# A decoder trunk on eight cores: gate product moved behind the weighted exps, three output projections in the first attention unit, later norm sums, another order of the first loads

### Which function is being tuned?

```python
for l in range(DEPTH):                                   # DEPTH = 4, N_A = 2
    shift, scale, gate = split(c_act @ ada_w[l] + ada_b[l], 3)   # c_act = silu(c)
    h = modulate(rmsnorm(x, norm_g[l]), shift, scale)
    if l < N_A:      # u, z = split(h @ w_in); p = per group trailing mean over 2,4,8,16 of u, minus u
        y = pool_mixer(...)            # ((p @ w_group) * scale * silu(z)) @ w_out
    else:            # q, z = split(h @ w_in); window 128, sinks, position bias, 16 heads, 2 K/V heads
        y = swa_sink_mixer(...)        # (softmax(q k + bias, sink) v * silu(z)) @ w_out
    x = x + gate * y
return rmsnorm(x, final_g)             # K/V: one projection of the normed x after the pooling layers
```

### What was edited?

1. Attention, VectorE: the gate of a unit moves up behind the weighted exps of the next unit, ahead of the normalisations and scalings; for units 0, 3 and 7 it stays where it was (behind them). The residual adds move with their projections, and in blocks 1 to 7 the normalised inputs start in unit 1 instead of 0 (`H_LATE`).
2. Attention, TensorE: three output projections in unit 0, two of them ahead of the scores, then two each in units 1 and 2 and one in unit 3. The transposes of units 0 and 3 move behind the scores of the next unit.
3. Attention, norm sums of blocks 2 to 8: from the end of a block behind the weighted sum of unit 0 of the next block, and ScalarE's part with them, behind the exps of unit 1.
4. Chunks 24 to 47: five per item in items 2 to 6 (four in item 6) instead of four in items 2 to 7.
5. Start: u of item 0, half of the next merge, u of item 1, the other half, on TensorE and ScalarE. Chunk q lies in place 7 - q; the shift chunks are loaded and multiplied from q = 0 up. GpSimd's load for the second merge waits for the second half of token tile 1.

```diff
 def ada_chunks(n):
-    if 2 <= n <= 7:
-        first, many = 24 + 4 * (n - 2), 4
-        return list(range(first, first + many))
+    if 2 <= n <= 6:
+        return list(range(24 + 5 * (n - 2), min(48, 29 + 5 * (n - 2))))
...
             for g in (3, 2, 1, 0):
+                pe_u(pe, 0, g)
                 if g > 0:
                     pe_merge(pe, 0, g - 1, 0)
+                pe_u(pe, 1, g)
+                if g > 0:
                     pe_merge(pe, 0, g - 1, 1)
-                pe_u(pe, 0, g)
-                pe_u(pe, 1, g)
...
-                dve_mac(dve, SCALE + q, wzf[:, q * 1024:(q + 1) * 1024], "d_w%d" % q, SCALE + q)
+                dve_mac(dve, SCALE + q, wzf[:, (7 - q) * 1024:(8 - q) * 1024], "d_w%d" % q, SCALE + q)
...
                 s = SLOT[g]
+                if s == 1:
+                    pool.wait_ge("d_x11", 1)
...
-                pool.wait_ge("v_mac", SHIFT + 2 * g)
+                pool.wait_ge("v_mac", SHIFT + 7 - 2 * g)
...
-            for q in range(7, -1, -1):
+            for q in range(8):
                 sp.wait_ge("v_mac", SCALE + q)
-                sp.dma_start(out=wzf[:, q * 1024:(q + 1) * 1024], in_=adaT[SHIFT + q])
+                sp.dma_start(out=wzf[:, (7 - q) * 1024:(8 - q) * 1024], in_=adaT[SHIFT + q])
...
             for n in range(16):
                 for u in range(8):
+                    if u == 0:
+                        if n > 0:
+                            pe_out(pe, n - 1, 0)
+                            pe_out(pe, n - 1, 1)
+                        pe_scores(pe, n, 1)
+                        if n > 0:
+                            pe_out(pe, n - 1, 2)
+                        pe_pv(pe, n, 0)
+                        if 0 < n < 8:
+                            pe_bstats(pe, n + 1)
+                        continue
                     if u < 7:
                         pe_scores(pe, n, u + 1)
+                    if u in (1, 4):
+                        pe_tr(pe, n, u - 1)
                     if u == 4 and n == 7:
                         pe_bbias(pe, 3, 0)
-                    for half in range(2):
-                        if u < 4 and n > 0:
-                            pe_out(pe, n - 1, 2 * u + half)
-                        if u >= 4 and n < 15:
-                            pe_q(pe, n + 1, 2 * (u - 4) + half)
-                        if half == 0:
-                            pe_pv(pe, n, u)
-                            if u == 6 and n > 8:
-                                pe_bstats(pe, ("f", n - 1))
-                    pe_tr(pe, n, u)
+                    if u < 4 and n > 0:
+                        pe_out(pe, n - 1, 2 * u + 1)
+                    if u >= 4 and n < 15:
+                        pe_q(pe, n + 1, 2 * (u - 4))
+                    pe_pv(pe, n, u)
+                    if u == 6 and n > 8:
+                        pe_bstats(pe, ("f", n - 1))
+                    if u < 3 and n > 0:
+                        pe_out(pe, n - 1, 2 * u + 2)
+                    if u >= 4 and n < 15:
+                        pe_q(pe, n + 1, 2 * (u - 4) + 1)
+                    if u != 3:
+                        pe_tr(pe, n, u)
...
-                if n < 7:
-                    pe_bstats(pe, n + 2)
...
+                    if u == 0 and 0 < n < 8:
+                        act_brs(act, n + 1)
...
-                    if n < 14:
+                    if 7 <= n < 14:
                         act_brs(act, n + 2)
...
+        H_EARLY = ((0, 1), (2, 3), (4, 5), (6, 7), (), (), (), ())
+        H_LATE = ((), (0, 1), (2, 3, 4), (5, 6, 7), (), (), (), ())
...
-                    if u > 0:
+                    if u in (1, 4):
                         dve_bm(dve, n, u - 1)
-                    if u < 4 and n > 0:
-                        dve_bres(dve, n - 1, 2 * u)
+                    if n > 0:
+                        for c in ((0, 1, 2), (3,), (5,), (7,))[u] if u < 4 else ():
+                            dve_bres(dve, n - 1, c)
                     dve_post(dve, n, u)
-                    if u < 4 and n > 0:
-                        dve_bres(dve, n - 1, 2 * u + 1)
                     if u < 7:
                         dve_pT(dve, n, u + 1)
-                    if u < 4 and n < 15:
-                        dve_bh(dve, n + 1, 2 * u)
-                        dve_bh(dve, n + 1, 2 * u + 1)
+                    if u not in (0, 3, 7):
+                        dve_bm(dve, n, u)
+                    if n > 0 and u in (1, 2):
+                        dve_bres(dve, n - 1, 2 * u + 2)
+                    if n < 15:
+                        for c in (H_LATE if 0 < n < 8 else H_EARLY)[u]:
+                            dve_bh(dve, n + 1, c)
```

More of the change, by code:

```diff
@@ L556, in act_start @@
             for g in (3, 2, 1, 0):
+                act_u(act, 0, g)
                 if g > 0:
                     act_merge(act, 0, g - 1, 0)
+                act_u(act, 1, g)
+                if g > 0:
                     act_merge(act, 0, g - 1, 1)
-                act_u(act, 0, g)
-                act_u(act, 1, g)
             for g in (3, 2, 1, 0):
@@ L620, in dve_mac @@
                                      accum_out=mods[:, col:col + 1]).then_inc("v_mac", col)
-            if col % 8 == 7 and col != SHIFT + 7 or col == SHIFT:
-                c0 = col - col % 8
+            if col % 8 == 7:
+                c0 = col - 7
                 dve.wait_ge("v_mac", col)
@@ L761, in dve_start @@
                 if g > 1:
-                    for q in range(4 * (g - 2) + 3, 4 * (g - 2) - 1, -1):
-                        dve_mac(dve, SHIFT + q, wzf[:, q * 1024:(q + 1) * 1024], "d_w%d" % q, SHIFT + q)
+                    for q in range(4 * (3 - g), 4 * (4 - g)):
+                        dve_mac(dve, SHIFT + q, wzf[:, (7 - q) * 1024:(8 - q) * 1024], "d_w%d" % q, SHIFT + q)
             for g in (3, 2, 1, 0):
@@ L961, in sync_a @@
             for q in range(8):
-                sp.dma_start(out=wzf[:, q * 1024:(q + 1) * 1024], in_=adaT[SCALE + q]).then_inc("d_w%d" % q, SCALE + q, 16)
-            for q in range(7, -1, -1):
+                sp.dma_start(out=wzf[:, (7 - q) * 1024:(8 - q) * 1024], in_=adaT[SCALE + q]).then_inc("d_w%d" % q, SCALE + q, 16)
+            for q in range(8):
                 sp.wait_ge("v_mac", SCALE + q)
-                sp.dma_start(out=wzf[:, q * 1024:(q + 1) * 1024], in_=adaT[SHIFT + q]).then_inc("d_w%d" % q, SHIFT + q, 16)
+                sp.dma_start(out=wzf[:, (7 - q) * 1024:(8 - q) * 1024], in_=adaT[SHIFT + q]).then_inc("d_w%d" % q, SHIFT + q, 16)
             for q in range(8):
@@ L1466, in vector_b @@
                 for u in range(8):
-                    if u > 0:
+                    if u in (1, 4):
                         dve_bm(dve, n, u - 1)
-                    if u < 4 and n > 0:
-                        dve_bres(dve, n - 1, 2 * u)
+                    if u == 4 and n == 7:
+                        dve_bbias(dve, 3, 0)
+                    if n > 0:
+                        for c in ((0, 1, 2), (3,), (5,), (7,))[u] if u < 4 else ():
+                            dve_bres(dve, n - 1, c)
                     dve_post(dve, n, u)
-                    if u < 4 and n > 0:
-                        dve_bres(dve, n - 1, 2 * u + 1)
                     if u < 7:
                         dve_pT(dve, n, u + 1)
-                    if u < 4 and n < 15:
-                        dve_bh(dve, n + 1, 2 * u)
-                        dve_bh(dve, n + 1, 2 * u + 1)
-                    if u == 4 and n == 7:
-                        dve_bbias(dve, 3, 0)
+                    if u not in (0, 3, 7):
[5 more added lines that the diff above has]
+                            dve_bh(dve, n + 1, c)
                     if u in (4, 5) and n < 7:
```

### What does the profiler show before the change?

One profiled execution on the slowest core, in us unless ns is written; L12 is line 12 of the kernel. 1 busy time (PEld: TensorE's weight loads), 2 busy tenths in 40 slices (PEclk: granted clock), 3 DMA queues, 4 the chain that ended last, 5 costly groups with the idle time before them and its releaser, 6 DMA issues.

```text
span 2788.6 us, 42077 instructions; the slowest of 8 cores (2760.0 to 2788.6 us)
## 1 busy us (share of the span) xinstructions
PE 2464.5 (88%) x14246; PEld 1156.0 (41%) x14246; DVE 1630.5 (58%) x3398; ACT 1173.2 (42%) x1577; POOL 46.2 (2%) x86
## 2 busy tenths in 40 slices
PE   3899999999998999999999878888888888888885
PEld 1454444444445444444444433333333443333332
DVE  2847656676437676666775255555555445555555
ACT  3424332344234234322344355555455455555542
POOL 0000000000010000000000000000000000000000
PEclk8999999999999999999999979999999999999997
DMA  9945555242344455544432611122214222222211
GB/s 205 163 129 121 129 113 124 70 108 79 115 138 130 107 127 143 139 126 134 108 114 70 219 45 63 76 91 91 88 65 151 91 107 91 91 91 91 91 61 76
DMA packets 48622, 304.97 MB, mean 109 GB/s; under 512 B 6240, under 2 KB 6240, under 8 KB 27232
## 3 DMA queue, kind: packets, MB, share of 16 engines
q1 hardware_dynamic: 39312, 232.56, 24.0%
q0 software_dynamic: 9104, 69.74, 13.3%
HBM read 276.32 MB, written 95.68 MB: 133 GB/s over the span
## 4 chain that ended last, share of the span: by engine, by line
PE 64%; DVE 17%; issue 8%; DMA 7%; ACT 4%; DVEq 1%; SPq 1%; ACTq 0%; POOL 0%; POOLq 0%
PE pb L72 39%; PE pq L72 20%; PE pv L72 4%; DVE P L93 3%; DMA stg<-adaT 3%; DVE hb L102 2%; DVE xb L102 2%; DVE sS L99 2%; DVE xsq L93 2%; DMA wz<-adaT 1%; ACT L78 1%; DMA xs_d<-xb 1%; DVE m L93 1%; DVE stg L102 1%; PE ps L72 1%
## 5 line engine op out<-in xcount | busy, mean ns | idle before, releaser
L72 PE MATMUL pb<-hb,wu 128*128 128x512 bf16 (+2 forms) x2304 | 477.3, 364 | 11.5 <-DVE hb L102 6.3
L72 PE MATMUL pb<-hb,wz 128*128 128x512 bf16 (+2 forms) x2304 | 472.8, 364 | 8.3 <-ACT ub L78 5.0
L72 PE MATMUL pb<-mb,wo 128*128 128x512 bf16 (+1 forms) x2176 | 456.1, 371 | 0.5 <-DVE mb L93 0.5
L78 ACT ACTIVATE zb<-pb,bias_sb 128x512 bf16<-128x512 f32 (+2 forms) x288 | 178.1, 654 | 581.0 <-PE pb L72 524.0
L78 ACT ACTIVATE P<-ps 128x1024 bf16<-128x1024 f32 x256 | 251.2, 1021 | 332.4 <-PE ps L72 332.2
L72 PEld LDWEIGHTS pb<-hb,wu 128*128 128x128 bf16 x2304 | 218.3, 98 | 259.8 <-issue 22.7
L72 PEld LDWEIGHTS pb<-hb,wz 128*128 128x128 bf16 x2304 | 218.2, 98 | 250.7 <-issue 11.1
L72 PEld LDWEIGHTS pb<-mb,wo 128*128 128x128 bf16 x2176 | 209.0, 98 | 244.9 <-issue 5.2
L78 ACT ACTIVATE ub<-pb,asw 128x512 f32<-128x512 f32 (+2 forms) x288 | 187.3, 657 | 292.1 <-PE pb L72 245.1
L72 PE MATMUL pq<-m,wo 128*128 128x512 bf16 x1024 | 267.5, 410 | 3.4 <-DVE m L93 2.4
L72 PE MATMUL pq<-hb,wq 128*128 128x512 bf16 x1024 | 251.5, 386 | 15.3 <-DVE hb L102 12.4
(11 more groups left out here) (113 smaller groups left out, 1933.7 us busy)
## 6 DMA issues: line engine op xcount, KB each, us to landing
stg<-adaT SPq DMA_DIRECT2D x96, 512.0 KB, 4.9
xs_d<-xb SPq DMA_DIRECT2D x43, 1024.0 KB, 4.7
xb<-xs_d SPq DMA_DIRECT2D x38, 1024.0 KB, 7.2
xb<-xs_d SPq DMA_DIRECT2D x16, 2048.0 KB, 8.3
xb<-xf SPq DMA_DIRECT2D x16, 1024.0 KB, 7.8
y<-xb SPq DMA_DIRECT2D x11, 1024.0 KB, 4.0
stg<-xs_d SPq DMA_DIRECT2D x10, 1024.0 KB, 7.3
wz<-adaT SPq DMA_DIRECT2D x16, 512.0 KB, 26.9
```

Source lines behind the costliest of these rows:

```text
L72: return Issued(self, self.eng and self.eng.matmul(*a, **k))
L78: return Issued(self, self.eng and self.eng.activation(*a, **k))
```

### How long did it take before?

| | us |
|---|---|
| median of 3 runs (2787.6 to 2802.65) | 2790.3 |
| the profiled execution | 2790.38 |
| its span on the slowest core (core 7) | 2788.6 |
| spans of the eight cores | 2760.0 to 2788.6 |
| TensorE busy | 2464.5 (88%) |
| VectorE busy | 1630.5 (58%) |
| ScalarE busy | 1173.2 (42%) |

### What was predicted before the run?

The bound was taken as TensorE's own work plus its waits for VectorE's gates and the norm sums. Attention 110 less 24 for the clock, chunks 6.8 and start 2.8 make 96 off 2790.4: 2694 us, range 2655 to 2735.

### What happened to the run time?

The kernel now needs 3.5% less time.

The changed kernel takes 2693.8 us (median of four runs, 2690.6 to 2699.0), the kernel before 2790.3 beside it (median of three, 2787.6 to 2802.7); the ratio of the means is 0.9645, 95% interval 0.9605 to 0.9684. Some executions are longer because the cores of one die show a lower granted clock than the others for part of the time (0.81 from 24 to 632 us on core 2 in the trace of gate_back), and the times and ratios here leave those out. Forecast were 2694 and a range of 2655 to 2735. The profiled execution of the changed kernel took 2690.6 us with a span of 2688.9 on core 4. The granted clock of its cores is 0.967 to 0.972, where it was 0.959 to 0.961; TensorE is busy 2441.1 us (91%), VectorE 1623.9 (60%).

A forecast was written before the change was run, and what follows sets the result against it.

The forecast's parts named there:

- VectorE's list: Units 0 to 3, blocks 1 to 7: VectorE's 21.9 us of work becomes the limit; 4.8 us less per block, 34 in all.
- Units 4 to 7: Gate ahead of normalisations and scalings: 2.5 us less per block in blocks 1 to 6 (15), 2.2 in 9 to 14 (13).
- here the two projections fill that wait: Blocks 8 to 14, unit 0: two out projections fill TensorE's 3.27 us wait for exps; 5.2 us less per block, 36 in all.
- The clock, 24 back: Slow projections, 1.7 us each, in half of two places (unit 0, first query projection) of 14 blocks take 24 us back.
- Five chunks, 6.8: Ahead of the first layer-1 merge in item 8: the 4.80 us wait goes and the merge runs faster, 6.8 us less.
- The start, 2.8: Start: VectorE's backlog goes, its last scale product ends at 57.4 instead of 60.2; 2.8 us less.
- Blocks 0 and 15, 12 in all: First and last attention blocks: fewer waits around the gate, 6 us less in each.
- rival 1: Attention: the clock never falls in the new units; 24 us more gain, 2670; chance 0.15.
- rival 2: Attention: the clock falls in both places of every block; 24 us less gain, 2718; chance 0.13.
- rival 3: Units 0 to 3, blocks 1 to 14: the pv, post, transpose, gate chain binds; 56 us taken back, 2750; chance 0.12.
- Rival 4: 14 attention blocks: short waits keep the clock low from unit 0 to the first query projection; about 2868; chance 0.03.
- Rival 5: Unit 0: norm sums still end the wait, their addition standing ahead of the exps; 21 us stay, 2715; chance 0.05.

The follow-up runs named there:

- gate_back: The changed kernel with every gate product back at the head of the next unit, behind the normalisations of its own: 0.9857 of the kernel before.
- thin_norms: late_all with VectorE's eight normalisations per block in blocks 1 to 15 done on 64 of 512 columns, output not the reference's: 0.9362 of the kernel before.
- sums_alone: The kernel before with only the norm sums of blocks 1 to 7 moved behind pv of unit 0, norm instructions and normalisations following: 1.0016 of the kernel before.
- late_all: The changed kernel with the norm sums of blocks 8 to 14 also put behind pv of unit 0: 0.9523 of the kernel before, 2655.9 to 2657.4 us.
- late_squares: late_all with each of ScalarE's four squares one gate projection earlier in blocks 1 to 7: 0.9535 of the kernel before, 2644.9 to 2670.4 us.
- chunks_alone: The kernel before with only five chunks of modulation weights per item in items 2 to 6, none in item 7: 0.9974 of the kernel before.

### Why was the prediction right, and where it was not?

- **What is late next in units 0 to 3: VectorE's list.** Right. Forecast were 30.8 us to pv of unit 4 in block 6, measured 30.3, and thin_norms shows the cause. The credit was not right: the prediction let the projections "fill the 4.00 us" as if that wait had a worth. The gate alone takes blocks 1 to 6 from 75.05 to 68.19, sums and projections together another 0.3; sums_alone shows the 4.00 us to be worth nothing by themselves.
- **Units 4 to 7.** Right in block 6: 18.0 forecast, 17.8 measured.
- **Blocks 8 to 14, "here the two projections fill that wait".** This step failed. The projections were moved ahead of the instruction that frees their bank, and the term counted engines and queues only. Forecast were 7.4 per block before the clock (44 in six), measured 18.2 with the clock in it. late_all, which takes that wait away, has 71.13 - 63.15 = 8.0 per block, 48 in six. The sign "blocks 9 to 14 about 64" showed it: 68.1.
- **The clock, 24 back.** Too large by some 5. In unit 0 the third projection was slow in blocks 3, 4, 5 and 7 only; the block-to-block times 66.85, 68.94, 68.36, 68.64, 66.85 (from the K/V product of block 1 on) price that at 1.5 to 2.1 each, some 7 in all. In blocks 8 to 14 the two projections behind the wait for `rs` were slow every time (4.9 to 5.3 us, 6.5 in block 8, where the same two take 3.62 in late_all), some 12 in all. At the first query projection it was slow in block 7 alone (2.71), and would cost nothing elsewhere, since VectorE's `hb` paces that place (the two rows of late_squares); "half of the two places" should have been most of the first and none of the second. There was clock to win as well: the kernel before has a slow first out projection, 2.8 to 3.6 us, in every one of blocks 1 to 14. By the mean granted clock of the two slowest cores (0.959 and 0.972) an estimated 230 us of the span stood at 1.2 GHz before and 150 after.
- **Five chunks, 6.8.** Right: 7.0 in chunks_alone.
- **The start, 2.8.** The sign was right, the step was not. By the prediction the last scale chunk "lands near 56 as before" and VectorE's backlog behind it goes. In the trace of the kernel before that chunk lands at 58.5, half a microsecond ahead of its product, so there was next to no backlog; in the changed kernel it lands at 53.3. The bytes are the same, but the second merge load now goes behind the token tile. By the norm sums of item 2 this is worth 3 to 6 us.
- **Why the sum was near all the same.** By the ledger 15.9 were missing in blocks 9 to 14, 7.0 came on top in the pooling part and 12.8 in the other blocks, where the gain per block without a slow projection was 75.05 - 66.85 = 8.2 instead of 7.3 and the clock took less. The two misses nearly cancel.
- **Blocks 0 and 15, 12 in all.** Block 15 to the end gave 7.4 against 6; block 0 is with block 1 in the second line of the ledger, 14.9 against 11.6.
- **A bad sign.** Waits of the transposes for `otm` above 2 us per block were named as a sign against the forecast; they came, 56.9 us, some 3.6 per block, and the blocks were shorter all the same. They are where TensorE stands while VectorE is behind, as the prediction's own text on unit 3 says; what they cost by themselves no run shows.
- **Rivals.** The clock fell neither nowhere (rival 1) nor in both places of every block (rival 2). The 56 us of rival 3 did not come: block 6 reached pv of unit 4 half a microsecond earlier than forecast. Rival 4, the slower one, did not come either. By the rule of the Trainium skill ("TensorE: Matmul & The Clock Gate", Part 1, on the peak-current limiter) a die on which three or more cores run dense matmuls is held at a reduced clock, so denser blocks should have lowered it; in the profiled executions of the two kernels it rose on every core (0.959 to 0.961 before, 0.967 to 0.972 after). Rival 5 has no ground, since the wait of unit 0 is gone, and sums_alone shows that its 21 us were not there to be kept.

The first line of the ledger, 16.6 us, compares two single cores. On the mean of the eight cores the norm sums ahead of block 0 come 14.9 us earlier (1587.9 for 1602.8): 5.6 of it up to the norm sums of item 2 (the start), 8.1 from there to those behind the merge of item 8 (the chunks), 1.2 behind. The cores of one kernel differ by more than that (the norm sums over 512 columns near 1500 us come at 1493.3 to 1521.1 in the kernel before). So the start and the chunks account for nearly all of it, each with more than was forecast.

What stays open is how much of the waits for out projections is the clock's, what the waits for `otm` that thin_norms leaves hang on, and why the clock falls at one of two like places.

late_all, the pair in all blocks beside the gate, beats both kernels: 0.9523 against the changed kernel's 0.9645, the intervals apart.

### What carries over to other kernels?

The length of a wait is not its worth: ask which engine has the longest list between two marks, and what leaves that engine idle; a 4.00 us wait per block was worth nothing, and another place for one 0.33 us instruction per unit some 97 us. When an instruction is moved ahead, list what its output place waits for (here a PSUM bank taken in turn), not only its inputs and its queue. And test the parts alone and together. Beside the gate, the late sums cost 2.2 us per block without the three projections, and the projections 2.6 to 2.8 without the sums; the missing one then brings 2.5 to 4.9, but most of that only takes back the loss. Beyond the gate alone the pair is worth 0.3 us per block in blocks 1 to 6 and 2.1 in blocks 8 to 14 (65.27 to 63.15 in late_all). An undo from the finished kernel therefore overstates a part.

### What was not expected of the hardware?

A projection behind the same wait of 2.03 us ran at 2.4 GHz in one block and at 1.2 in the next (late_squares), and nothing in the rows shown tells which it will be. And one wait in GpSimd's queue, which puts its second merge load behind a token tile of SyncE's, brought the product of the last of eight equal chunks forward by 5 us (57.9 to 53.0, means of eight cores), with the same bytes to load.
